# One decoder-like stack on one core: the within-chunk inverse on 32x32 blocks

## The chip, the cores and the metric

One core of one Trainium2 chip runs the whole program: three transformer-like blocks, one behind the other, on 256 tokens of width 2048, in fp32. The metric is the device time in microseconds; lower is better. The time before the change is 3284.51 us, the median of three runs (3284.24 to 3284.9).

## The reference, cut to what matters

The change lies in the first block, in its RWKV-7 time mixing: a recurrence over tokens for each of 16 heads, with a state of 64 x 64.

```python
def _rwkv7_mixer(h, p_r, p_k, p_v, ...):
    ...
    def step(state, inp):
        rt, wt, kt, vt, kkt, at = inp
        sa = jnp.einsum('bhvk,bhk->bhv', state, -kkt)
        state = (state * wt[:, :, None, :] + sa[..., None] * (kkt * at)[:, :, None, :]
                 + vt[..., :, None] * kt[..., None, :])
        yt = jnp.einsum('bhvk,bhk->bhv', state, rt)
        return state, yt
    ...
    _, y = lax.scan(step, state0, seq_major)
    ...

def first_block(x, ...):
    h = _rms_norm(x, pre_norm_g[l])
    proj = h @ w_in[l]
    p_r, p_k, p_v, z_r, q_a, k_a_att, v_a, z_a, m_r, m_a = jnp.split(proj, split_points, axis=-1)
    y_r = _rwkv7_mixer(h, p_r, p_k, p_v, ...) * jax.nn.silu(z_r)
    y_a = _chunk_band_attention(q_a, k_a_att, v_a, rel_bias[l]) * jax.nn.silu(z_a)
    ...
```

`reference` then feeds the result through `second_block` and `third_block`, which the change doesn't touch.

## The kernel before

**The main stream.** Nearly all of the time goes into products of the tokens with weight matrices. The weights are cut into slots, numbered q; SyncE loads them into `ring`, ScalarE and VectorE split each into a high and a low part (`w_parts`, L2647 and L2654), and TensorE multiplies (L2759 with the high part, L2763 with the low part; L2681 and L2687 in sections that stream wide). The results are sums in the PSUM tile `gp`. Each section (v1, qk1, rkv, gates, ...) is a run of slots.

**Work beside it.** Everything else (norms, attention, the recurrence) is written as `Thread`s: generators that issue some instructions of one engine and then yield a tick. `Beside.run(place)` is called at fixed places between the slots of the main stream and runs each generator as far as its ticks, by start, pace and the table `MOVED`, have come due. So the order of instructions on every engine is fixed when the program is built; each engine runs its own list in order and waits at semaphores. TensorE's part of the recurrence is `rwkv_tensor`; it runs in the gates section, at 0.28 slots a tick, between and within the slots' products.

**The recurrence.** The 256 tokens are taken in 4 chunks of 64. In a chunk the tokens depend on each other through a strictly triangular 64 x 64 matrix (`ab`, one for each head and chunk), and the kernel needs the inverse of identity minus it. 16 heads are taken as 8 pairs: the two heads of a pair stand in partitions 0 to 63 and 64 to 127 (`HS`), and two pairs, the "even" and the "odd" object in `rwkv`, are worked on together. A pass (`i` = 0 to 3) does one even and one odd pair; there are four passes.

**The inverse.** It is built by doubling. Level 0 inverts the diagonal blocks of 2. Level l, from 1 to 5, joins pairs of inverted blocks of 2^l into blocks of 2^(l+1). `xx[:, 0]` and `xx[:, 1]` hold the inverse so far and its transpose, for 4 chunks. GpSimd cuts out of `ab` the part that level l needs (`al`, by the mask `level[l]`): the off-diagonal quarters of the blocks of 2^(l+1). Up to level 4 these lie inside the two 32 x 32 blocks on the diagonal; at level 5 the only part that isn't zero is one 32 x 32 quarter. Then, for each of the two objects:

1. TensorE multiplies `al` with half of the columns of the transpose, the product y (L1391): for each of 4 chunks and each head one matmul of 64 rows, 64 weight columns and 32 streamed columns, 8 in all. The sums of one head go to the other head's partitions (`ACROSS`).
2. ScalarE copies y from PSUM to `yb` (L1241).
3. TensorE multiplies with the inverse (L1399, which the last level leaves out, and L1401): the second product.
4. VectorE adds the results into `xx` (L1165, L1169).

Product y is issued at tick t, the second product at t + 2; depending on the tick's place, products of the main stream stand between them or not. All these matmuls go through the helper `mm`, so that the trace shows them under its line, L1285, with the PSUM tile `sidep`. The names `high` and `low` in its rows are the memory areas that the operands lie in: blocks of the even object read `high` alone, those of the odd one `low` too.

Of the kernel before, what the change touches and what calls it, by code (L numbers as in the profile page):

```python
# [193 lines left out]
def build_kernel(nc, I, out_dram):  # L194
    ctx = ExitStack()
    with ctx:
# [790 lines left out]
        def block_columns(a, l, u):  # L987

            return a.rearrange("p c (b u w) -> p c b u w", u=2, w=1 << l)[:, :, :, u, :]
# [290 lines left out]
        def rwkv_tensor(pe):  # L1280
            HS = [slice(0, 64), slice(64, 128)]
            ACROSS = [(HS[0], HS[1]), (HS[1], HS[0])]

            def mm(out, lhs, rhs, start=True, stop=True):
                return pe.matmul(out, lhs, rhs, start=start, stop=stop, skip_group_check=True)  # L1285

            def crossed(rw, n):

                return HS[n ^ rw.th], HS[n]
# [16 lines left out]
            for i in range(4):  # L1306
# [9 lines left out]
                for rw in rwkv:  # L1316
# [5 lines left out]
                    for t in range(2):  # L1322
                        m = mm(rw.x[:, t * P:(t + 1) * P], t1[0:65, t * P:(t + 1) * P], w2p[0:65, j * P:(j + 1) * P])
# [57 lines left out]
                for l in range(1, 6):  # L1381
                    t = t0 + 14 + 4 * (l - 1)
                    yield t
                    for rw in rwkv:
                        if l == 1:
                            rw.ac.wait(pe, "bonus", i)
                        rw.po.wait(pe, f"al{l}", i)
                        rw.dv.wait(pe, "x0" if l == 1 else f"xx{l - 1}", i)
                        for c in range(4):
                            for s, o in ACROSS:  # L1390
                                m = mm(rw.x[o, c * 32:(c + 1) * 32], rw.al[s, l % 2, c, :], block_columns(rw.xx[s, 1], l, 0)[:, c])  # L1391
                        rw.pe_.did(m, f"y{l}")
                    yield t + 2
                    for rw in rwkv:
                        rw.ac.wait(pe, f"y{l}", i)
                        for c in range(4):
                            if l < 5:
                                for s, o in ACROSS:
                                    mm(rw.yk[s, c * 32:(c + 1) * 32], rw.xx[o, 0, c, :], block_columns(rw.yb[o], l, 0)[:, c])  # L1399
                            for s, o in ACROSS:  # L1400
                                m = mm(rw.x[o, 256 + c * 32:256 + (c + 1) * 32], rw.yb[o, c, :], block_columns(rw.xx[o, 0], l, 1)[:, c])  # L1401
                        rw.pe_.did(m, f"xx{l}")
                for c in range(4):
                    t = t0 + 34 + 6 * c
# [1437 lines left out]
```

## Time and profile before

| What | Value |
|---|---|
| Time, median of 3 runs | 3284.51 us (3284.24 to 3284.9) |
| Time of the profiled execution | 3285.42 us |
| Its span, first to last instruction | 3283.5 us |
| TensorE busy | 3258.8 us, 99% |
| VectorE, ScalarE, GpSimd busy | 65%, 46%, 11% |
| Granted TensorE clock | 0.998 of full speed |
| Mean HBM traffic | 180 GB/s |

Busy is the share of the span in which an engine has at least one instruction at work. Matmuls overlap, and their ends are modelled; the distance between the starts of two matmuls tells more than their durations. An fp32 matmul of `mm` stands in the trace as two records, each with its own weight load (engine PEld).

### The profile page before, as it was taken

What the parts mean: (1) busy time and instruction counts of PE and PEld (TensorE: products, weight loads), DVE (VectorE), ACT (ScalarE), POOL (GpSimd) and SP (SyncE); (2) the same over time, 40 slices, a digit from 0 to 9 for tenths busy, and PEclk for the clock granted to TensorE, in tenths of its full rate; (3) what the DMA queues carried; (4) which work ended last, traced back from release to release, by engine and by line L of the source; (5) the groups of instructions that cost most, each with busy time, mean ns of one, the idle gap of its engine ahead of it and who ended that gap; (6) DMA issues with size and microseconds to landing.
All of it is one profiled execution on the core that took longest, in us unless ns stands there. A gap on an engine that the chain in (4) does not pass through costs nothing.

```text
span 3283.5 us, 50845 instructions
## 1 busy us (share of the span) xinstructions
PE 3258.8 (99%) x21280; PEld 2829.2 (86%) x21280; DVE 2130.6 (65%) x2792; ACT 1509.9 (46%) x2047; POOL 358.6 (11%) x356
## 2 busy tenths in 40 slices
PE   9999999999999999999999999999999999999999
PEld 8888888888878888888888888888888888888887
DVE  6468666567487667776765556656778765456654
ACT  5355434344544455445443444444455544334443
POOL 3000233310102003211000000012000100000000
PEclk9999999999999999999999999999999999999999
DMA  7455434356546456555656556556555555556554
GB/s 247 152 181 180 146 131 132 129 168 227 181 138 211 161 179 225 173 180 189 195 181 201 187 179 197 195 172 196 181 174 167 188 186 203 193 182 197 197 193 154
DMA packets 533065, 594.98 MB, mean 181 GB/s; under 512 B 16773, under 2 KB 475365, under 8 KB 532326
## 3 DMA queue, kind: packets, MB, share of 16 engines
q1 hardware_dynamic: 532694, 591.48, 55.2%
q8 instruction: 169, 2.77, 0.3%
q14 instruction: 58, 0.48, 0.0%
q10 hardware_dynamic: 144, 0.26, 0.0%
HBM read 585.32 MB, written 6.32 MB: 180 GB/s over the span
## 4 chain that ended last, share of the span: by engine, by line
PE 96%; DVE 2%; ACT 1%; POOL 0%; issue 0%; DMA 0%; SPq 0%; POOLq 0%; ACTq 0%; DVEq 0%
PE gp L2759 49%; PE gp L2763 25%; PE gp L2681 10%; PE gp L2687 5%; PE sidep L1285 3%; DVE w_parts L2654 1%; PE sidep L1571 0%; PE sidep L1575 0%; PE sidep L1853 0%; DMA high<-x 0%; PE sidep L1991 0%; PE sidep L833 0%; PE sidep L834 0%; DVE x_parts L2500 0%; ACT w_parts L2647 0%
## 5 line engine op out<-in xcount | busy, mean ns | idle before, releaser
L2654 DVE TENSOR_TENSOR w_parts<-ring,w_parts 128x1024 fp32r<-128x1024 f32 x1084 | 1369.5, 1286 | 386.4 <-ACT w_parts L2647 384.1
L2647 ACT ACTIVATE w_parts<-ring 128x1024 fp32r<-128x1024 f32 x1084 | 1109.0, 1052 | 465.9 <-PE gp L2687 231.6
L2759 PE MATMUL gp<-x_parts,w_parts 128*128 128x512 f32 x5264 | 1306.3, 394 | 0.0
L2759 PEld LDWEIGHTS gp<-x_parts,w_parts 128*128 128x128 f32 x5264 | 956.2, 188 | 183.7 <-issue 2.6
L2763 PEld LDWEIGHTS gp<-x_parts,w_parts 128*128 128x128 f32 x5264 | 691.6, 191 | 38.8 <-issue 2.5
L2763 PE MATMUL gp<-x_parts,w_parts 128*128 128x256 f32 x5264 | 715.4, 284 | 0.4 <-DVE w_parts L2654 0.3
L2227 ACT ACTIVATE lo_half<-gp 128x512 f32<-128x512 f32 x221 | 132.1, 598 | 728.0 <-PE gp L2759 451.8
L2759 PE MATMUL gp<-ff_parts,w_parts 128*128 128x512 f32 x1792 | 430.5, 391 | 0.0
L2759 PEld LDWEIGHTS gp<-ff_parts,w_parts 128*128 128x128 f32 x1792 | 328.7, 188 | 63.2
L2346 DVE TENSOR_TENSOR stage<-gp,lo_half 128x512 f32<-128x512 f32 x168 | 116.0, 690 | 310.6 <-ACT lo_half L2227 308.5
L2681 PE MATMUL gp<-w_parts,ff_parts 128*128 128x512 f32 x1024 | 273.7, 389 | 0.0
L2763 PEld LDWEIGHTS gp<-ff_parts,w_parts 128*128 128x128 f32 x1792 | 230.9, 191 | 10.3 <-issue 1.0
L2763 PE MATMUL gp<-ff_parts,w_parts 128*128 128x256 f32 x1792 | 235.7, 283 | 0.0
L2681 PEld LDWEIGHTS gp<-w_parts,ff_parts 128*128 128x128 f32 x1024 | 192.2, 188 | 39.9
L658 POOL TENSOR_TENSOR low<-low 128x512 f32<-128x512 f32 (+1 forms) x38 | 59.6, 1575 | 1126.3 <-ACT low L649 655.3
L2681 PE MATMUL gp<-w_parts,x_parts 128*128 128x512 f32 x576 | 158.8, 398 | 3.7 <-issue 3.7
L2687 PE MATMUL gp<-w_parts,ff_parts 128*128 128x512 f32 x512 | 157.5, 389 | 0.0
L2681 PEld LDWEIGHTS gp<-w_parts,x_parts 128*128 128x128 f32 x576 | 107.5, 189 | 26.3 <-issue 4.3
L2243 ACT ACTIVATE ff_parts<-stage 128x512 fp32r<-128x512 f32 x64 | 40.5, 632 | 166.9 <-DVE stage L2383 166.9
L2687 PEld LDWEIGHTS gp<-w_parts,ff_parts 128*128 128x128 f32 x512 | 96.1, 188 | 19.9
L2346 DVE TENSOR_TENSOR high<-gp,lo_half 128x512 f32<-128x512 f32 x45 | 31.1, 690 | 109.3 <-ACT lo_half L2227 109.3
L2687 PE MATMUL gp<-w_parts,x_parts 128*128 128x512 f32 x288 | 91.1, 397 | 0.6 <-DVE w_parts L2654 0.6
(364 smaller groups left out, 1932.2 us busy)
## 6 DMA issues: line engine op xcount, KB each, us to landing
ring<-w_in SPq DMA_DIRECT2D x219, 1024.0 KB, 5.1
ring<-w_ff SPq DMA_DIRECT2D x128, 1024.0 KB, 5.8
ring<-w_up SPq DMA_DIRECT2D x64, 1024.0 KB, 5.9
ring<-w_down SPq DMA_DIRECT2D x64, 1024.0 KB, 5.0
ring<-w_out SPq DMA_DIRECT2D x48, 1024.0 KB, 5.5
ring<-w_branch_attn SPq DMA_DIRECT2D x8, 1024.0 KB, 5.5
ring<-w_branch_rwkv SPq DMA_DIRECT2D x8, 1024.0 KB, 5.6
gate_scratch<-stage SPq DMA_DIRECT2D x16, 256.0 KB, 2.2
```

The source lines that it names most:

```text
L658: m = pool.tensor_tensor(self.acc[k], self.acc[k], self.sq[b - 1][k], ALU.add)
L1285: return pe.matmul(out, lhs, rhs, start=start, stop=stop, skip_group_check=True)
L2227: act.activation(lo_half[:, k % 2], gp[:, k % 2, :, 1, :], ACT.Copy).then_inc(lo_copied, 1)
L2243: act.activation(ff_parts[:, 2 * b:2 * b + 2, 0, :], st, ACT.Copy).then_inc(ff_high_split, 1)
L2346: v.tensor_tensor(to, gp[:, k % 2, :, 0, :], lo_half[:, k % 2], ALU.add).then_inc(block_evacuated, 1)
L2647: act.activation(w_parts[:, q % PARTS, 0], ring[:, u % RING, SLOT * (q % 2):SLOT * (q % 2) + SLOT, :], ACT.Copy).then_inc(high_split, 1)
L2654: v.tensor_tensor(w_parts[:, q % PARTS, 1], ring[:, u % RING, SLOT * (q % 2):SLOT * (q % 2) + SLOT, :], w_parts[:, q % PARTS, 0].bitcast(F ...
L2681: pe.matmul(wide_sums(k, t), operand(s, b, s.chunks * n + c)[:, half, tokens], w[:, 0, c, :], start=(n == 0 and c == 0 and half == 0), sto ...
L2687: m = pe.matmul(wide_sums(k, t), operand(s, b, s.chunks * n + c)[:, 0, tokens], w[:, 1, c, :], start=False, stop=(n == s.slots - 1 and c = ...
L2759: return pe.matmul(gp[:, k % 2, j, :, :], w_parts[:, q % PARTS, 0, c, j * P:(j + 1) * P], operand(s, b, SLOT * n + c), start=(n == 0 and c ...
L2763: return pe.matmul(gp[:, k % 2, j, 0, :], w_parts[:, q % PARTS, 1, c, j * P:(j + 1) * P], operand(s, b, SLOT * n + c)[:, 0, :], start=Fals ...
```

## The change

Product y at levels 2 to 4 no longer multiplies the whole 64 x 64 `al` of a head; it multiplies its two diagonal 32 x 32 blocks, each with its own 16 columns. One matmul (64 rows, 64 weight columns, 32 streamed columns) becomes two (32 rows, 32 weight columns, 16 streamed columns). At level 5 both products multiply the one 32 x 32 quarter alone, with 32 streamed columns. Level 1, the part L1399 of the second product, the second product of levels 1 to 4 and all other engines' instructions stay as they are.

```diff
+            def half(s, b):
+                return slice(s.start + 32 * b, s.start + 32 * b + 32)
+
...
                         for c in range(4):
-                            for s, o in ACROSS:
-                                m = mm(rw.x[o, c * 32:(c + 1) * 32], rw.al[s, l % 2, c, :], block_columns(rw.xx[s, 1], l, 0)[:, c])
+                            if l == 1:
+                                for s, o in ACROSS:
+                                    m = mm(rw.x[o, c * 32:(c + 1) * 32], rw.al[s, l % 2, c, :], block_columns(rw.xx[s, 1], l, 0)[:, c])
+                            elif l < 5:
+                                for b in range(2):
+                                    for s, o in ACROSS:
+                                        m = mm(rw.x[half(o, b), c * 32 + b * 16:c * 32 + (b + 1) * 16],
+                                               rw.al[half(s, b), l % 2, c, b * 32:(b + 1) * 32],
+                                               block_columns(rw.xx[half(s, b), 1, :, b * 32:(b + 1) * 32], l, 0)[:, c])
+                            else:
+                                for s, o in ACROSS:
+                                    m = mm(rw.x[half(o, 1), c * 32:(c + 1) * 32], rw.al[half(s, 0), l % 2, c, 32:64],
+                                           rw.xx[half(s, 0), 1, c, 0:32])
                         rw.pe_.did(m, f"y{l}")
                     yield t + 2
...
                             for s, o in ACROSS:
-                                m = mm(rw.x[o, 256 + c * 32:256 + (c + 1) * 32], rw.yb[o, c, :], block_columns(rw.xx[o, 0], l, 1)[:, c])
+                                if l < 5:
+                                    m = mm(rw.x[o, 256 + c * 32:256 + (c + 1) * 32], rw.yb[o, c, :], block_columns(rw.xx[o, 0], l, 1)[:, c])
+                                else:
+                                    m = mm(rw.x[half(o, 0), 256 + c * 32:256 + (c + 1) * 32], rw.yb[half(o, 1), c, 0:32],
+                                           rw.xx[half(o, 1), 0, c, 32:64])
```

What stands in TensorE's program, first pass, level 2 and the start of level 3, before (each `mm` counts once here; `64x32` is rows by streamed columns of the result):

```order
L2763 MATMUL gp<-x_parts,w_parts 128x256 x8
L1285 MATMUL sidep<-high 64x32 x8
L1285 MATMUL sidep<-low 64x32 x8
L2759 MATMUL gp<-x_parts,w_parts 128x512 x8
L1285 MATMUL sidep<-high 64x32 x16
```

The same place after:

```order
L2781 MATMUL gp<-x_parts,w_parts 128x256 x8
L1285 MATMUL sidep<-high 32x16 x16
L1285 MATMUL sidep<-low 32x16 x16
L2777 MATMUL gp<-x_parts,w_parts 128x512 x8
L1285 MATMUL sidep<-high 64x32 x16
```

Nothing changes its place: the even and the odd block of product y hold 16 smaller matmuls each instead of 8, and a main product stands between them and the second product, as before. At level 3 of the same pass, and at eight other places, none stands between.

TensorE's program again, level 5 of the second pass, where y and the second product follow each other, before:

```order
L2763 MATMUL gp<-x_parts,w_parts 128x256 x8
L1285 MATMUL sidep<-high 64x32 x8
L1285 MATMUL sidep<-low 64x32 x8
L1285 MATMUL sidep<-high 64x32 x8
L1285 MATMUL sidep<-low,high 64x32 x8
L2759 MATMUL gp<-x_parts,w_parts 128x512 x8
```

The same place after:

```order
L2781 MATMUL gp<-x_parts,w_parts 128x256 x8
L1285 MATMUL sidep<-high 32x32 x8
L1285 MATMUL sidep<-low 32x32 x8
L1285 MATMUL sidep<-high 32x32 x8
L1285 MATMUL sidep<-low,high 32x32 x8
L2777 MATMUL gp<-x_parts,w_parts 128x512 x8
```

Here the counts stay and the matmuls are smaller.

## Rows read from the trace of the kernel before

**Rows 1.** The page, busy time: us, share of the span, instructions.

```profile
PE 3258.8 (99%) x21280; PEld 2829.2 (86%) x21280; DVE 2130.6 (65%) x2792; ACT 1509.9 (46%) x2047; POOL 358.6 (11%) x356
```

**Rows 2.** The page, chain that ended last, by engine.

```profile
PE 96%; DVE 2%; ACT 1%; POOL 0%; issue 0%; DMA 0%; SPq 0%; POOLq 0%; ACTq 0%; DVEq 0%
```

**Rows 3.** Busy time by stretch: PE, PEld, DVE, ACT, POOL, clock, DMA, GB/s.

```profile
380.00:720.00 340.00, 335.79 (x5031) 284.98 (x5030) 206.97 (x398) 138.43 (x263) 106.90 (x103) 1.00 0.40 131
```

**Rows 4.** TensorE's waits, 380 to 720 us: us, times, longest.

```profile
PE sidep L1285 <- DVE high L1188: 1.3, 3, 0.4
PE sidep L1285 <- issue: 1.1, 2, 0.9
...
```

**Rows 5.** Timeline, TensorE, level 2, first pass: start, us, what.

```profile
405.37 0.65 PE L1285 MATMUL sidep<-high 64*64 64x32 f32 x16
405.85 0.63 PE L1285 MATMUL sidep<-low 64*64 64x32 f32 x16
406.42 2.11 PE L2759 MATMUL gp<-x_parts,w_parts 128*128 128x512 f32 x8
```

**Rows 6.** Timeline, TensorE, odd object's second product of that level.

```profile
408.94 0.23 PE L1285 MATMUL sidep<-high,low 64*64 64x32 f32 x2
408.96 0.23 PE L1285 MATMUL sidep<-low,high 64*64 64x32 f32 x2
409.00 0.23 PE L1285 MATMUL sidep<-high,low 64*64 64x32 f32 x2
...
409.35 0.23 PE L1285 MATMUL sidep<-high,low 64*64 64x32 f32 x2
```

**Rows 7.** Timeline, TensorE, products of 64 streamed columns.

```profile
396.36 0.23 PE L1285 MATMUL sidep<-consts,high 64*64 64x64 f32 x2
...
396.42 0.22 PE L1285 MATMUL sidep<-consts,high 64*64 64x64 f32 x2
```

**Rows 8.** Timeline, TensorE, 128 weight columns with 2 streamed columns.

```profile
622.33 1.05 PE L1285 MATMUL sidep<-headones,high 128*128 128x2 f32 x8 [0.19 <-ACT high L1257]
623.24 0.96 PE L2763 MATMUL gp<-x_parts,w_parts 128*128 128x256 f32 x6
```

**Rows 9.** Timeline, matmuls and weight loads at the head of a block.

```profile
430.64 0.27 PE L1285 MATMUL sidep<-high 64*64 64x64 f32 x1
...
430.66 0.27 PE L1285 MATMUL sidep<-low 64*64 64x64 f32 x1
...
430.64 0.13 PEld L1285 LDWEIGHTS sidep<-high 64*64 64x64 f32 x1
...
430.66 0.13 PEld L1285 LDWEIGHTS sidep<-low 64*64 64x64 f32 x1
```

**Rows 10.** Timeline, TensorE, level 3, first pass.

```profile
410.66 0.66 PE L1285 MATMUL sidep<-high 64*64 64x32 f32 x16
411.15 0.63 PE L1285 MATMUL sidep<-low 64*64 64x32 f32 x16
411.69 0.67 PE L1285 MATMUL sidep<-high 64*64 64x32 f32 x32
```

**Rows 11.** Timeline, ScalarE, the copies of that level.

```profile
411.36 0.28 ACT L1241 ACTIVATE high<-sidep 128x128 f32<-128x128 f32 x1 [3.10 <-PE sidep L1285]
411.83 0.28 ACT L1241 ACTIVATE high<-sidep 128x128 f32<-128x128 f32 x1 [0.19 <-PE sidep L1285]
```

**Rows 12.** Timeline, TensorE, level 5, third pass.

```profile
587.80 0.66 PE L1285 MATMUL sidep<-high 64*64 64x32 f32 x16
...
588.83 0.66 PE L1285 MATMUL sidep<-high 64*64 64x32 f32 x16
589.32 0.63 PE L1285 MATMUL sidep<-low,high 64*64 64x32 f32 x16
589.88 0.96 PE L2759 MATMUL gp<-x_parts,w_parts 128*128 128x512 f32 x3
```

**Rows 13.** Timeline, ScalarE, the copies of that level.

```profile
588.50 0.28 ACT L1241 ACTIVATE high<-sidep 128x128 f32<-128x128 f32 x1 [2.80 <-PE sidep L1285]
588.97 0.28 ACT L1241 ACTIVATE high<-sidep 128x128 f32<-128x128 f32 x1 [0.19 <-PE sidep L1285]
```

## The prediction

> **What bounds the kernel now.** I read the page from the top. TensorE is busy 99% of the span [rows 1], and the chain of work that ended last is TensorE for 96% of it [rows 2]. That could still hide waits in the stretch that the change touches, so next comes the table of stages: from 380 to 720 us, where the recurrent inverse runs, TensorE is busy 335.79 of 340.00 us at a granted clock of 1.00, while VectorE has 206.97 and ScalarE 138.43 [rows 3]. The view of waits for the same stretch names only a few: the longest sum is 1.3 us for three waits on VectorE's L1188, the states of the chunks, which come after the inverse [rows 4]. TensorE runs its instructions in program order, and behind each block of the inverse stands a product of the main stream (gp) whose weights are there. So a nanosecond taken off TensorE's blocks comes off the end, unless TensorE then waits for the ScalarE copy between the two products of a level. That exception carries half of the sum.
>
> **What one block costs.** A product y of one level and one of the two threads ("even", "odd") is 8 matmuls, two records each in the trace: 16 records [rows 5]. The even block's first matmul starts at 405.37, the odd one's at 405.85; the next gp product starts at 406.42. The two matmuls of a pair sit in two different quarters of the array (upper rows to lower columns, and the reverse), so 16 records are 8 rounds of two, 0.46 to 0.48 us in all, 0.058 us a round. The second product of the level sits in four quarters: its rows show pairs starting at 408.94, 409.00 and so on to 409.35, seven rounds of four records in 0.41 us, again 0.058 [rows 6]. Four quarters take as long as two. So a round lasts as long as one quarter needs for its own weight load and matmul, and quarters don't hinder one another.
>
> What sets those 0.058 us? Not the streamed columns: with 64 columns (396.36 to 396.42) the round is 0.06 as well, as with 32 [rows 7]. Where 128 columns of weights serve only 2 streamed columns, eight records take 623.24 - 622.33 = 0.91 us, 0.11 each [rows 8]. Weights of 64 columns take 0.058, of 128 columns 0.11: the load of the weights, proportional to their columns, with a few ns on top. On that line 32 columns give 0.058 - (0.112 - 0.058)/2 = 0.031 us. No row shows weights of 32 columns, so this is bounded: above by 0.058 (nothing won by narrower weights), below by the rate at which records start. At the head of a block four matmuls start between 430.64 and 430.66 and four weight loads beside them in the same 0.02 us [rows 9]; four quarters then need 0.026, two 0.013. I take 0.031, since two row groups lie on the line and the starts leave room for it.
>
> **The change, part by part.** Only TensorE's program changes; the other engines' copies, masks and sums keep their places and sizes.
>
> Levels 2 to 4, product y: 8 matmuls (64 rows, 64 weight columns, 32 streamed) become 16 (32, 32, 16). They sit in four separate squares of 32 rows by 32 columns, each on its own strip of rows and of columns, so the block is still 8 rounds, now of four. From a block's start to its last matmul are 7 rounds: 7 x (0.058 - 0.031) = 0.19, less 0.013 for two more starts in the last round: 0.18 us saved. Two blocks in a row (15 rounds) save 15 x 0.027 - 0.013 = 0.39.
>
> How much of it reaches the end depends on what follows. In TensorE's order there are 4 passes x 3 levels = 12 such pairs of blocks. Three of them (levels 2 and 4 of the first pass, level 4 of the third) have gp products behind them, as in [rows 5], and save both blocks: 3 x 0.39 = 1.17 us. In the other nine the second product follows at once. There the chain is: even block ends at 410.66 + 0.66 = 411.32, ScalarE copies from 411.36 for 0.28, and the second product starts at 411.69 [rows 10, 11]. The odd block (411.15) lies under that copy, so its saving is lost; the even block's 0.18 stays: 9 x 0.18 = 1.6 us. The even thread's second product (0.46 us) is longer than the wait for the odd copy, so the odd one adds no wait.
>
> Level 5, product y: the 8 matmuls stay 8, with 32 rows, 32 weight columns and 32 streamed columns, in two squares. A round is 0.031. In the first pass gp products follow: 15 x 0.027 = 0.4 us. In the other three the even block alone counts: 7 x 0.027 = 0.19.
>
> Level 5, second product (also 8 matmuls, one kind only): in the first pass 0.4 us again. In the other three, as at 588.83 to 589.32 to 589.88 [rows 12], the odd block must wait for the odd copy. ScalarE's two copies take 0.28 each [rows 13] and will run back to back, so the odd block starts 0.28 after the even one instead of 0.49, and takes 7 x 0.031 + 0.03 = 0.25 to its last start instead of 0.41: 0.90 becomes 0.53, 0.37 saved. Level 5 in all: 0.8 + 3 x (0.19 + 0.37) = 2.5 us.
>
> Costed at nothing: the change between array layouts. A gap between the last start in the quarters and the next gp product is there now (odd block's last start at 405.85 + 0.63 - 0.22 = 406.26, gp at 406.42 [rows 5]) and stays. Between y and the second product of a level 2 to 4 there is a new one, but the ScalarE copy leaves TensorE about 0.3 us there, twice that gap. The 384 more records of matmuls are inside the rounds.
>
> Sum: 1.2 + 1.6 + 2.5 = 5.3, with rounding 5.2 us. From the profiled execution, 3285.42 us (span 3283.5 and 1.9 around it), that gives 3280.2. It was 0.9 above the median of the runs, 3284.51; from the median the forecast is **3279.3 us**, 0.16% faster. A measurement of this kernel can tell about 0.2%, 6.6 us, from no change: the forecast is a gain inside that.
>
> **The rivals.**
>
> *No floor gained (B).* Each matmul has a minimum that doesn't shrink with narrower weights. Then a round stays 0.058; a block of levels 2 to 4 pays two more starts, 12 x 0.015 = +0.2 us, and level 5 is as before: 3284.7. For it: no row shows a round below 0.058. Against it: in [rows 8] a record with 2 streamed columns takes twice the time of one with 32, so the weights decide and not a minimum per matmul. The Trainium skill, "TensorEngine Tiling (Array Packing)", section Instruction Overhead, says that a matmul has some 60 cycles of overhead, so that one streamed column costs as much as 60, and warns against taking a tiling factor from a dimension that is already small; levels 2 to 4 do just that (32 columns become 16, twice the matmuls). [Rows 7], 64 columns in the time of 32, agree with it as far as the streamed side goes; read alone it gives this rival's 3284.7.
>
> *Starts bind (C).* Loads and matmuls share the issue in the long run. Eight starts of 0.0066 us are 0.053 us a round of four, so levels 2 to 4 give only 9 x 0.02 + 3 x 0.06 = 0.4 us; level 5 with two squares keeps its 2.5. Total 2.9: 3281.6. For it: the densest stretch in [rows 6] has four pairs per 0.058 and no denser stretch of length is seen. Against it: [rows 9], where loads and matmuls start side by side.
>
> *Squares in turn (D), slower.* The four 32x32 squares don't load side by side, because two or all of them share a way into the array that the 64x64 quarters did not share. All four in turn are 4 x 0.031 = 0.124 us a round: an even and an odd block last 15 x 0.124 + 0.1 = 1.96 instead of 0.90, and now outlast the ScalarE copy. The second product starts 1.96 + 0.15 after the first load instead of 411.69 - 410.66 = 1.03: 9 x 1.08 + 3 x 1.06 = 12.9, and about 0.5 at level 5: 3297.9. It turns slower than before from a round of 0.058 on, and shows beyond 0.2% from about 0.093. For it: no row has matmuls on 32-row strips. Against it: four 64x64 quarters overlap fully [rows 6].
>
> *It reaches the end in part, or more.* If records on strips of 32 rows end sooner than the 0.23 us of [rows 6], by 0.02 say, each of the 12 waits for ScalarE begins that much earlier: 0.2 us more. With rounds at the lower bound everything together is 7 us: 3277.5.
>
> **How the numbers follow.** Forecast (A, round near 0.031): 0.58, 3278.5 to 3280.3 by itself. C: 0.20, 3280.3 to 3283. B: 0.12, 3284.7. D: 0.06. Better than the lower bound of the starts allows for most terms: 0.04. The range takes A, C and B: 3277.6 to 3284.9, and leaves D and a little below out. Faster by over 0.2% (below 3277.9) needs nearly the lower bound everywhere: 0.06. Slower by over 0.2% is D: 0.06. Within 0.2%: 0.88.
>
> **What would show it.** In the profile after: y blocks of levels 2 to 4 as 32 records that start about 0.25 us apart (even to odd) instead of 0.48; level 5's 16 records in 0.25 as well; in the nine adjacent places the second product still about 0.37 us behind the end of the even block, with TensorE idle there; and gp products elsewhere unchanged. Wrong if the blocks keep 0.46 us (B), if level 5 shrinks and levels 2 to 4 don't (C), if 32 records take near 1 us (D), or if the blocks shrink and the end doesn't move, which would mean that a wait elsewhere in the gates stage takes the time back.

## The result, and the profile after

The changed kernel takes 3292.2 us (median of 7 runs, 3288.11 to 3299.73), the kernel before 3284.9 beside it (7 runs, 3283.97 to 3286.27). The ratio is 1.0022, interval 1.0013 to 1.0032: slower by 0.2%, where 0.16% faster was forecast. In these runs the scatter has grown from 2 us to 12.

The page looks like that of before. TensorE is as busy [rows 1] and ends the chain as before [rows 2]; only the instructions are more. From its parts 1, 3 and 4, the busy times, the instruction transfers (queue, packets, MB, share) and the chain by engine:

```profile
PE 3260.8 (99%) x21664; PEld 2827.5 (86%) x21664; DVE 2131.3 (65%) x2792; ACT 1510.1 (46%) x2047; POOL 359.2 (11%) x356
...
q8 instruction: 172, 2.82, 0.3%
...
PE 97%; DVE 1%; ACT 1%; issue 1%; POOL 0%; DMA 0%; SPq 0%; POOLq 0%; ACTq 0%; DVEq 0%
```

Half a percent in a share is 16 us, so the page can't settle it. I went to the blocks first. First pass, level 2, as in [rows 5] (start, duration, what):

```profile
405.68 0.44 PE L1285 MATMUL sidep<-high 32*32 32x16 f32 x32
405.95 0.45 PE L1285 MATMUL sidep<-low 32*32 32x16 f32 x32
406.33 0.97 PE L2777 MATMUL gp<-x_parts,w_parts 128*128 128x512 f32 x3
```

The even block lasts 0.27 us instead of 0.48, and block start to main product is 0.65 instead of 1.05: 0.40 saved where 0.39 was forecast. The saving is there. So something else takes it and more, and the stretch from 380 to 720 us must show it. By pieces of it (columns as in [rows 3]):

```profile
380.00:410.00 30.00, 28.92 (x562) 25.15 (x561) 19.80 (x34) 13.28 (x28) 12.91 (x12) 1.00 0.40 131
410.00:440.00 30.00, 27.08 (x458) 21.74 (x459) 11.51 (x25) 8.19 (x16) 4.06 (x5) 0.77 0.32 108
440.00:550.00 110.00, 108.24 (x1666) 91.11 (x1667) 68.08 (x133) 45.44 (x87) 38.79 (x33) 1.00 0.43 140
...
580.00:600.00 20.00, 18.13 (x465) 14.97 (x454) 9.44 (x19) 7.27 (x15) 6.46 (x7) 0.91 0.36 118
...
660.00:680.00 20.00, 17.51 (x384) 14.98 (x384) 8.94 (x17) 6.44 (x13) 7.63 (x8) 0.91 0.37 122
```

Two things stand here that [rows 3] doesn't have. TensorE idles more: 2.9 us in the second row, 1.9 and 2.5 in the last two. And its granted clock, 1.00 all through before, is 0.77, 0.91 and 0.91. A mean of 0.77 over 30 us is 2 x 0.23 x 30 = 13.8 us at 1.2 GHz instead of 2.4; the others make 3.6 each, 21 us together (20.5 by the trace's own records of the clock: 13.7, 3.4 and 3.4). The waits of the same stretch, against [rows 4]:

```profile
PE sidep L1285 <- issue: 4.8, 3, 2.8
PE gp L2777 <- issue: 2.3, 1, 2.3
PE sidep L1285 <- DVE high L1188: 1.3, 3, 0.4
```

"issue" is idle time in which TensorE waited for nothing that the profile shows. It has grown from 1.1 us to 7.1, in four stops. The longest one, in the timeline of the first pass, level 3, odd object's second product:

```profile
412.09 0.14 PEld L1285 LDWEIGHTS sidep<-low,high 64*64 64x64 f32 x1
412.10 0.23 PE L1285 MATMUL sidep<-high,low 64*64 64x32 f32 x2
412.12 0.22 PE L1285 MATMUL sidep<-low,high 64*64 64x32 f32 x1
...
415.11 0.13 PEld L1285 LDWEIGHTS sidep<-low,high 64*64 64x64 f32 x1 [2.88 <-issue]
...
415.57 1.97 PE L2777 MATMUL gp<-x_parts,w_parts 128*128 128x512 f32 x4
```

In the middle of a block, between two like matmuls with no semaphore between them, 2.99 us pass from one matmul's start to the next one's. (The lengths of stops in the text go from start to start; the views and the table below count the idle time alone, which is 0.2 to 0.4 us less.) Behind it the main products take 0.49 us each (1.97 for 4) instead of 0.26 (2.11 for 8 in [rows 5]): the clock has fallen. It isn't in a 32x32 square, and one of the four is in the main products themselves (third column: engine):

```profile
664.76 0.96 PE L2777 MATMUL gp<-x_parts,w_parts 128*128 128x512 f32 x3
667.98 0.77 PE L2777 MATMUL gp<-x_parts,w_parts 128*128 128x512 f32 x2 [2.25 <-issue]
```

What the four have in common is their number. Counting TensorE's records (loads, matmuls, semaphore waits) from the program's start, they stand before record 5825, 8129, 11201 and 13761: each leaves 193 when divided by 256. So do the two short stops of the kernel before. And 44,034 records in 172 instruction packets of 16 KB, by the page's q8 row, are 256 a packet. The stops stand at the borders between fetched blocks of instructions. (The one other long idle time put down to issue, 3.7 us near 906 us before and 915 after, leaves 126; it stands in both kernels alike.) The transfers during the long stop (busy share and GB/s in 40 slices of 0.075 us; queues as above):

```profile
DMA  5321101111800000000020000000000000000000
GB/s 178 109 96 55 55 27 55 55 55 41 246 14 0 0 0 0 0 0 0 0 109 0 0 0 0 0 0 0 0 0 0 0 0 0 0 0 0 0 0 0
...
q1 hardware_dynamic: 66, 0.06, 5.6%
q8 instruction: 1, 0.02, 2.0%
```

One instruction packet moves at 412.9 us, and then the DMA engines have next to nothing to do; TensorE goes on 2.2 us after the packet began. During the stop there was room for more. But the packet began 3.7 us after TensorE had crossed the border before (409.17 us), and those 3.7 us were full. For each of the four stops, the stretch from the border before to the start of the next instruction packet, and the one from there to where TensorE goes on (columns as in [rows 3]; the last but one is DMA's busy share):

```profile
409.17:412.91 3.74, 3.04 (x142) 2.66 (x134) 2.65 (x7) 1.50 (x3) 1.42 (x2) 1.00 0.81 267
412.91:415.11 2.20, 0.00 (x1) 0.00 (x1) 0.00 (x0) 0.00 (x0) 0.00 (x0) 1.00 0.04 12
490.94:491.82 0.88, 0.88 (x66) 0.88 (x64) 0.20 (x1) 0.81 (x2) 0.88 (x2) 1.00 1.01 355
491.82:494.27 2.45, 1.95 (x83) 1.69 (x76) 1.95 (x5) 0.69 (x2) 0.20 (x1) 1.00 0.10 35
580.55:582.91 2.36, 2.36 (x115) 2.18 (x110) 1.84 (x5) 0.97 (x2) 0.92 (x2) 1.00 0.96 329
582.91:585.20 2.29, 0.67 (x48) 0.46 (x37) 2.00 (x2) 1.04 (x3) 2.10 (x2) 1.00 0.04 12
662.87:665.61 2.74, 2.62 (x132) 2.30 (x132) 2.35 (x7) 1.50 (x3) 2.20 (x3) 1.00 1.01 342
665.61:667.98 2.37, 0.12 (x2) 0.00 (x1) 1.48 (x1) 0.00 (x0) 2.37 (x2) 1.00 0.06 18
```

Each time the DMA engines were busy (0.81 to 1.01, with q1, the queue of the weights) until the packet began, and nearly idle behind it; and each time TensorE went on 2.2 to 2.45 us after the packet's start. The fourteen kernels below have 36 stops in all from 380 to 730 us, and each ends 2.16 to 2.55 us after an instruction packet began; none of their 579 borders between 380 and 720 us was crossed sooner than 2.16 us after its packet's start. Of the packets that began more than 1.25 us behind a border, 147 of 190 had the weights' queue busy for 75% or more of that time; of those that began 0.2 to 1.25 us behind it, 39 of 224. So a stop is what is left of two terms when the work between two borders is taken off: the packet's late start, mostly behind transfers of weights, and some 2.3 us from there. That the weights hold the packet up is read from the traces; no run varied them.

Theory S, with which the experiments began: the added instructions outrun the fetch, TensorE stops at a border, and after a long stop its clock is granted at 1.2 GHz for a while. In the profiled execution, one of the slower ones (3294.97 us), the terms are 6.0 us more idle, 20.5 us at half clock, 5.5 us of savings (below), and a span that grew by 9.6. The rivals were Q (the 32x32 squares by themselves make TensorE stop or its clock fall), later called N, and V (scatter).

### The profile page after: what moved, and what is told of

Read it like the earlier page. It is cut to its first block, busy times and chain, and to the rows that moved or that the text cites. A ratio compares the mean times of both kernels' runs of the same rounds, so it can differ in the third digit from the quotient of the medians.

```text
span 3293.1 us, 51613 instructions
## 1 busy us (share of the span) xinstructions
PE 3260.8 (99%) x21664; PEld 2827.5 (86%) x21664; DVE 2131.3 (65%) x2792; ACT 1510.1 (46%) x2047; POOL 359.2 (11%) x356
## 4 chain that ended last, share of the span: by engine, by line
PE 97%; DVE 1%; ACT 1%; issue 1%; POOL 0%; DMA 0%; SPq 0%; POOLq 0%; ACTq 0%; DVEq 0%
PE gp L2777 49%; PE gp L2781 25%; PE gp L2699 11%; PE gp L2705 5%; PE sidep L1285 3%; DVE w_parts L2672 0%; PE sidep L1589 0%; PE sidep L1593 0%; DMA high<-x 0%; PE sidep L1871 0%; PE sidep L2009 0%; PE sidep L834 0%; PE sidep L833 0%; ACT w_parts L2665 0%; PE sidep L960 0%
```

## The experiments

All were timed against the kernel before on the same chip (medians there 3284.9 to 3286.4 us). "Stops" is the idle time put down to issue from 380 to 730 us, "1.2 GHz" the time at that level there, both in the profiled execution; "rate" is TensorE's records per us in a block of product y at levels 2 to 4 (before: 16 matmuls and 16 loads in 0.48 us). The profiled execution is a single one for each kernel, and it need not be the median one. Level 5's edits are in changed, the kernels named l5, after_slow, after_apart and after_shift64; not in l24_only, twin_quarters2, split_columns and the kernels named before.

| Kernel | Records added | Rate | Stops us | 1.2 GHz us | Median us | Ratio |
|---|---|---|---|---|---|---|
| before | 0 | 67 | 1.1 | 0 | | 1 |
| changed | 768 | 237 | 7.1 | 20.5 | 3292.2 | 1.0022 (1.0013 to 1.0032) |
| l5_only | 0 | 67 | 1.1 | 0 | 3282.67 | 0.9993 (0.9984 to 1.0002) |
| l24_only | 768 | 237 | 8.1 | 6.8 | 3296.43 | 1.003 (1.0021 to 1.004) |
| after_slow | 768 | 133 | 6.2 | 6.8 | 3290.34 | 1.0014 (1.0005 to 1.0023) |
| twin_quarters2 | 768 | 133 | 6.9 | 3.4 | 3295.78 | 1.0032 (1.002 to 1.0045) |
| split_columns | 768 | 67 | 1.3 | 0 | 3296.78 | 1.0037 (1.0023 to 1.0051) |
| before_pause | 0 | 67 | 0.3 | 13.7 | 3295.03 | 1.0025 (1.0016 to 1.0034) |
| after_apart | 768 | 237 | 4.7 | 3.4 | 3286.15 | 1.0007 (0.9998 to 1.0016) |
| l5_apart | 0 | 67 | 0 | 0 | 3283.76 | 0.9994 (0.9985 to 1.0003) |
| before_shift152 | 64 waits | 67 | 0.2 | 0 | 3282.88 | 0.9991 (0.9982 to 0.9999) |
| before_late152 | 152 waits | 67 | 0 | 0 | 3282.98 | 0.9993 (0.9984 to 1.0002) |
| after_shift64 | 768, 32 waits | 237 | 7.8 | 13.7 | 3295.59 | 1.0027 (1.0017 to 1.0037) |
| l5_shift | 64 waits | 67 | 0.7 | 0 | 3280.75 | 0.9984 (0.9975 to 0.9993) |

**The change in two halves.** l5_only keeps the kernel before at levels 2 to 4:

```diff
-                            if l == 1:
+                            if l < 5:
                                 for s, o in ACROSS:
                                     m = mm(rw.x[o, c * 32:(c + 1) * 32], rw.al[s, l % 2, c, :], block_columns(rw.xx[s, 1], l, 0)[:, c])
-                            elif l < 5:
-                                for b in range(2):
...
                             else:
```

> Level 5's edits alone; levels 2 to 4 as before, so TensorE's program has as many instructions as before, 384 of its records on 32x32 quarters. Theory S (the added instructions outrun the instruction fetch: TensorE stands still at a border of 256 instructions, and after a long stop its clock is granted at 1.2 GHz for a while): no new stop, granted clock 1.00 throughout 380 to 720 us, and level 5's saving of 2.5 us is seen: ratio 0.9992 (0.9987 to 0.9997), little scatter. Rival Q (matmuls on 32x32 quarters by themselves let the clock fall, few rows and columns at work): clock falls behind level 5's blocks (about 463, 545, 586 and 668 us), ratio 1.001 or more. Rival V (the 7 us were scatter or the state of a run): no difference between this and the whole change, both near 1.000.

l24_only is the other half: level 5 as before, y at levels 2 to 4 as changed.

> Levels 2 to 4 alone, with the 768 added records of TensorE; level 5 as before. Theory S: stops of 1 to 3 us without a wait inside or behind the small matmuls, each at the same remainder (193 of 256) of TensorE's recorded instructions, 5 us or more in sum, and stretches at half clock behind the long ones; ratio 1.0025 (1.001 to 1.004), with more scatter than the kernel before. Rival Q: clock falls also where no stop is, at blocks of levels 2 to 4, and none at level 5; the same ratio, but the time lies in half-clock stretches alone. Rival V: 0.9992 to 1.000.

Level 5 alone gave what S said: no new stop, a clock of 1.00, and a median 2.5 us lower, though the interval of its ratio still reaches 1. Third pass, against [rows 12]:

```profile
586.70 0.44 PE L1285 MATMUL sidep<-high 32*32 32x32 f32 x16
586.98 0.42 PE L1285 MATMUL sidep<-low 32*32 32x32 f32 x16
587.52 0.44 PE L1285 MATMUL sidep<-high 32*32 32x32 f32 x16
587.79 0.42 PE L1285 MATMUL sidep<-low,high 32*32 32x32 f32 x16
588.14 1.66 PE L2771 MATMUL gp<-x_parts,w_parts 128*128 128x512 f32 x6
```

2.08 us from the first block to the main product became 1.44, with 32x32 squares throughout and the clock at 1.00. All of the loss is in levels 2 to 4, with 11.3 us: its stops in the view of waits are

```profile
PE sidep L1285 <- issue: 5.8, 4, 2.6
PE gp L2772 <- issue: 2.3, 1, 2.3
```

at the records of the changed kernel and one more (11457), each at remainder 193. V is out.

**Is it the count, the squares or the rate?** Three kernels with exactly the change's 768 added records in y of levels 2 to 4. split_columns has no square: each matmul is written as two halves of 16 streamed columns, on the same 64x64 weights.

```diff
-                            for s, o in ACROSS:
-                                m = mm(rw.x[o, c * 32:(c + 1) * 32], rw.al[s, l % 2, c, :], block_columns(rw.xx[s, 1], l, 0)[:, c])
+                            for b in range(2 if 2 <= l < 5 else 1):
+                                n = 16 if 2 <= l < 5 else 32
+                                for s, o in ACROSS:
+                                    m = mm(rw.x[o, c * 32 + b * n:c * 32 + (b + 1) * n], rw.al[s, l % 2, c, :],
+                                           block_columns(rw.xx[s, 1, :, 2 * b * n:2 * (b + 1) * n], l, 0)[:, c])
```

> The kernel before with product y of levels 2 to 4 written as twice as many matmuls, but on whole 64x64 quarters: each matmul of 64 rows, 64 weight columns and 32 streamed columns becomes two with the same weights and 16 streamed columns each. That adds exactly the instructions that the change adds (384 matmul records with their weight loads) and has no 32x32 square; a block takes 0.93 us instead of 0.46, and by that alone 7 to 11 us are added (3 pairs by 0.93, 9 by 0.46 to 0.9). Theory S: a run of dense matmuls gets longer at the same rate of instructions, so more borders of 256 fall into it: stops without a wait at remainder 193, 3 to 7 us in sum, and a half-clock stretch behind one of them is likely; ratio 1.004 to 1.008. Rival Q (only 32x32 squares do it): no stop beyond the two of the kernel before, clock 1.00 from 380 to 720 us: ratio 1.002 to 1.0034.

The blocks doubled (start, duration, what):

```profile
405.26 1.11 PE L1285 MATMUL sidep<-high 64*64 64x16 f32 x32
406.21 1.09 PE L1285 MATMUL sidep<-low 64*64 64x16 f32 x32
407.23 0.96 PE L2762 MATMUL gp<-x_parts,w_parts 128*128 128x512 f32 x3
```

Each of the twelve pairs of blocks costs 0.92 us more, 11.0 in all, and that is the 10.9 measured. The stops stayed at 1.3 us, not the 3 to 7 expected of S. So the count alone does little: S as first stated fell. Either the squares do it, or more records in the same time. after_slow keeps the squares and the count and takes the speed away:

```diff
+                                        w = 1 << l
+                                        cols = block_columns(rw.xx[half(s, b), 1, :, b * 32:(b + 1) * 32], l, 0)[:, c:c + 1]
-                                        m = mm(rw.x[half(o, b), c * 32 + b * 16:c * 32 + (b + 1) * 16],
+                                        m = mm(rw.x[half(o, b)].rearrange("p (k c b n) -> p k c b n", k=4, c=4, b=2)[:, :, c, b],
                                                rw.al[half(s, b), l % 2, c, b * 32:(b + 1) * 32],
-                                               block_columns(rw.xx[half(s, b), 1, :, b * 32:(b + 1) * 32], l, 0)[:, c])
+                                               cols.to_broadcast([32, 4, 16 // w, w]))
```

> The whole change with each 32x32 square of levels 2 to 4 streaming its 16 columns four times over, into PSUM columns that nothing reads: the same squares, the same number of instructions, at the same places, only slower. In the kernel before 64 streamed columns took a round of 0.06 us; if that holds here, a block of levels 2 to 4 takes some 0.46 us again, as before the change. Theory S, as the run with split columns left it (not the added instructions as such, but more of them in less time outrun the fetch): stops at remainder 193 of 2 us or less in sum, no half-clock stretch from 380 to 720 us, the time that of level 5's edits alone: ratio 0.9993 (0.9985 to 1.0005). Rival N (the number of instructions or the squares themselves): stops of some 8 us and half-clock stretches as in the changed kernel, without the 2.85 us that it saves in levels 2 to 4: ratio 1.003. If a round stays at 0.031, the run is the changed kernel again and tells nothing.

The even block took 0.48 us again (405.27 to 405.75), but the stops hardly shrank, 6.2 us instead of the 2 expected, the clock fell twice, and the ratio missed the forecast too. That left N open, since these are still squares; and the rate, 133 against 67, is still double. twin_quarters2 decides: 64x64 quarters only, the two idle ones working along.

```diff
+                            if 2 <= l < 5:
+                                for s in HS:
+                                    mm(rw.yk[s, 128 + c * 32:128 + (c + 1) * 32], rw.al[s, l % 2, c, :], block_columns(rw.xx[s, 1], l, 0)[:, c])
                             for s, o in ACROSS:
```

> The kernel before, no 32x32 square in it; in product y of levels 2 to 4 the two quarters of the array that y leaves idle get the same matmuls again, into PSUM columns of another bank that nothing reads. That adds exactly the change's 384 matmul records with their weight loads, at the same places of the program, so that the borders of 256 instructions stand where they stand in the changed kernel; four quarters take a round of 0.058 us as two do (rows 6), so a block keeps its 0.46 us. The run with the squares streaming four times over had the same count in the same time, on 32x32 squares, and stops of 7.5 us. Theory S (more instructions in the same time outrun the fetch, whatever their shape): stops at remainder 193 of 5 to 8 us in sum, near 412, 580 to 585 and 662 us, a half-clock stretch of 3.4 us or more behind one of them: ratio 1.0018 (1.001 to 1.003). Rival N (32x32 squares): the two short stops of the kernel before, 1.5 us in sum, clock 1.00: ratio 1.0000 to 1.0003.

The blocks keep 0.48 us, and the stops are back (the ratio, 1.0032, lies just above the forecast's range), at records 5825, 11201, 11457 and 13761, as in after_slow. From the timeline:

```profile
410.86 0.67 PE L1285 MATMUL sidep<-high 64*64 64x32 f32 x32
411.34 0.65 PE L1285 MATMUL sidep<-low 64*64 64x32 f32 x32
411.92 0.67 PE L1285 MATMUL sidep<-high 64*64 64x32 f32 x32
...
412.60 0.22 PE L1285 MATMUL sidep<-low,high 64*64 64x32 f32 x1
414.38 0.24 PE L1285 MATMUL sidep<-low,high 64*64 64x32 f32 x1 [1.57 <-issue]
```

and from its waits and its stretches (the fall of the clock is behind the stop at 585 us):

```profile
PE sidep L1285 <- issue: 4.8, 3, 1.8
PE gp L2762 <- issue: 2.1, 1, 2.1
```

```profile
380.00:580.00 200.00, 196.32 (x3332) 167.05 (x3331) 123.44 (x233) 80.61 (x161) 72.60 (x70) 1.00 0.41 132
580.00:600.00 20.00, 16.86 (x318) 14.53 (x317) 5.94 (x14) 5.24 (x11) 4.26 (x5) 0.91 0.24 78
```

N is out: squares aren't needed. With 768 records added the stops jump with the rate, from 1.3 us at 67 a us to 6.2 and 6.9 at 133; doubling the rate again adds little (6.2 to 7.1 with level 5's edits, 6.9 to 8.1 without). The rate counts by the time that it leaves between two borders: the change's records fit into less of it than the packet needs.

**The clock by itself.** before_pause lets TensorE stand still without touching its program. ScalarE comes late with one copy, in the first pass, level 3:

```diff
+PAUSE = 11
...
+                        if l == 3 and i == 0 and not self.th:
+                            for n in range(PAUSE):
+                                act.activation(paused_to[:, 0:1], ident[:, 0:1], ACT.Copy).then_inc(paused, 1)
+                                act.wait_ge(paused, n + 1)
```

> The kernel before, no 32x32 square and no added TensorE instruction; ScalarE does 11 one-column copies, each waiting for the last, ahead of its copy of the even y of level 3 in the first pass, so that TensorE stands still there for some 2.5 to 3 us (11 by 0.19 and the waits between) at 411 us, where the changed kernel has its stop of 2.99 us. Theory S with the clock as its consequence: the granted clock falls to 1.2 GHz within some microseconds behind the wait, for 3.4 us or a multiple; time up by the wait and half of the slow stretch, 2.7 + 1.7 = 4.4 us at least, 9.5 at most: ratio 1.0013 to 1.003. Rival Q (small squares make the clock fall, not the standing still): the wait alone, 2.7 us, clock 1.00: ratio 1.0008.

The wait (timeline), and the stretches:

```profile
411.27 0.63 PE L1292 MATMUL sidep<-low 64*64 64x32 f32 x16
414.39 0.42 PE L1292 MATMUL sidep<-high 64*64 64x32 f32 x14 [2.49 <-ACT high L1248]
```

```profile
410.00:440.00 30.00, 27.51 (x389) 22.90 (x387) 10.72 (x23) 10.30 (x27) 4.05 (x5) 0.77 0.31 107
440.00:720.00 280.00, 277.63 (x4074) 235.00 (x4074) 169.12 (x335) 115.74 (x217) 90.35 (x86) 1.00 0.40 131
```

A wait of 2.5 us between small matmuls, and the clock is 0.77 over the same 30 us as in the changed kernel: 13.8 us at 1.2 GHz. The span grew by 7.6 (3291.1 against 3283.5); 2.5 are the wait, 0.8 came back from stops that this run didn't have, so the slow stretch cost 5.9 us, 0.43 for each of its microseconds, more than twice the wait. By that price the changed kernel's 20.5 us cost 8.8, and 8.8 + 6.0 - 5.5 = 9.3 against 9.6 measured. The price comes from one pair of profiled executions, so the agreement is good to a microsecond or two.

**Moving the borders.** Waits that are long satisfied, put into TensorE's program long before the recurrence, shift what lies where between the borders. Not all of those that I wrote were kept: 32 of 64 here.

```diff
                     side.run(q)
+                    if 16 <= q < 80:
+                        pe.wait_ge(high_split, 1)
```

> The whole change, with 64 waits that are long satisfied put into TensorE's program, one a slot in slots 16 to 79, long before the recurrence: the borders of 256 instructions fall 64 instructions earlier in the same program. The waits themselves cost nothing that shows (TensorE's queue is full there). Theory S: the four stops at 411.8, 493.3, 583.2 and 665.0 us go or move; what stops there are again stand at remainder 193 of 256 with the added waits counted; with the spacing of the shifted borders I estimate stops of 6 us in sum instead of 8, and another pattern of half-clock stretches; the time moves by 1 to 8 us, most likely down: ratio 1.001 (0.9985 to 1.003). Rival Q: stops and clock falls stay at their places in the program and the ratio stays 1.0022. Rival V: the time stays and nothing is at 193.

Four stops stand before the same record numbers as in the changed kernel, the waits counted: 32 instructions earlier in the program, the last of them now between small matmuls and no longer in the main products. A fifth is new (13505). That is S's mark and not Q's. But the stops came to 7.8 us, not 6, and the time did not fall, as I had thought more likely (1.0027 against 1.0022, with overlapping intervals).

before_shift152 is the kernel before with such waits in slots 2 to 101, of which 64 were kept:

> The kernel before, not one 32x32 square in it, with 152 long satisfied waits in TensorE's slots 2 to 101: the borders fall 152 instructions earlier. Theory S: the two short stops of the kernel before (0.39 us at 486.2, 1.15 us at 577.1) move to other places at remainder 193 and grow, 2 to 6 us in sum by the spacing of the shifted borders; where one is over 1.5 us the clock may fall behind it: ratio 1.0005 to 1.003. Rivals Q and V: no stop at new places, no clock fall, ratio 1.000.

The stop of 1.15 us at 577 is gone and 0.2 us is left: 2.2 us faster by the medians, with no work changed. The interval of the ratio ends at 0.9999, and the idle time that went is 0.9 us; where the rest comes from is not shown. The sign was wrong, as the borders lay 64 and not 152 earlier. before_late152 mended that: four waits a slot (on `low_split` and `unit_loaded`) in slots 8 to 83, which leave two instructions each.

> What before_shift152 was meant to be: the kernel before with 152 long satisfied waits in TensorE's program (2 to a slot in slots 8 to 83, all of them kept), so that the borders of 256 instructions lie 152 earlier from there on. No matmul is added, moved or changed. With the starts of the kernel before, four pairs of borders are then 3.55 to 3.7 us apart (none under 3.9 before). Theory S: stops at remainder 193 of 2 to 6.5 us in sum instead of 1.5, at places where the kernel before has none (at 10 to 11 us in sum and a half-clock stretch the most): ratio 1.0005 to 1.003. Rival V (waits cost nothing, borders mean nothing): ratio 1.000, no stop at 193.

A second miss, and one that stands: no stop at all, though borders lie 3.57 us apart there (408.4 to 412.0). So the distance between borders doesn't decide alone: the packet for the second of them began at 407.2, ahead of the first. In the changed kernel 2.94 us of work between two borders met a packet that began late, 3.7 us behind the first, when the weights ahead of it were through. What else sets a packet's start, which can lie over 3 us ahead of a border as well, stays open.

**Room between the blocks.** after_apart lets main products stand between any two pairs of blocks; l5_apart is the same order with level 5's edits alone.

```diff
+class Apart(float):
+    pass
...
                 tick, n = next(g, None), n + 1
+                if isinstance(tick, Apart):
+                    break
...
-                    yield t
+                    yield Apart(t)
...
-                    yield t + 2
+                    yield Apart(t + 2)
```

> The whole change, all its instructions, with one rule more in the order of TensorE's program: at every level product y and the second product, and the next level's y, never stand at the same place, so that a run of main products is always between two pairs of blocks. Theory S (dense runs of small matmuls outrun the fetch): more time passes between the borders of 256 instructions there, the stops shrink to under half of the 8 us, and the clock falls at one place at most; then the savings come through, those of the odd blocks and the waits for ScalarE (9 by 0.3) with them: ratio 0.9975 (0.9965 to 0.999), unless VectorE or ScalarE comes late at the new places, which would show as waits on VectorE's L1165 and L1169 at 1 us or more each. Rival Q (the squares themselves): clock falls as in the changed kernel, 1.001 or more.

> Level 5's edits alone, in the order of after_apart: tells what the order gives by itself. Theory S: no stop over 1 us at remainder 193; the waits for ScalarE go (12 by 0.3, less 0.15 for each of the changes between block and main products), on top of level 5's saving: ratio 0.9985 (0.998 to 0.9993); after_apart lies below it by up to 4.7 us if its stops are gone, above it by as much as its stops and slow stretches take. Rival V: no difference between the two and none to the kernel before.

The whole change gained some 5 us by it (ratio 1.0007 after 1.0022) and is about where the kernel before is. The stops fell from 7.1 to 4.7 us, the time at 1.2 GHz from 20.5 to 3.4: the direction of S, but neither the half nor the ratio of 0.9975 that it forecast. The order gives nothing by itself. I had counted 0.3 us of waiting for ScalarE at each place, but the odd block fills most of that; in l5_only the odd block starts at 411.49 and the second product at 412.03, one block later. Each place instead has one more change between small and main products; that this takes up the little that is left is likely, not shown.

**Better than both.** l5_shift is l5_only with the waits of before_shift152:

> Level 5's edits alone and the same added waits as in before_shift152, of which the trace showed 64 in TensorE's program (2 to a slot and repeats fall away), so that the borders of 256 instructions lie 64 earlier. There the two stops of the kernel before were gone, with 2.2 us. Theory S (stops are the instruction fetch's, and go with the borders' places): the stop of 1.15 us that level 5's edits alone still show near 576 us goes too, no stop at remainder 193, clock 1.00 in 380 to 720 us; the two savings add, 2.4 + 1.9: ratio 0.9987 (0.9981 to 0.9993). Rival V (scatter): 0.9995 or more. Rival Q (32x32 squares): a fall of the clock in the stretch, 0.9995 or more.

3280.75 us, all 11 runs from 3280.11 to 3281.99, the interval (0.9975 to 0.9993) below 1. The stop at 576 us is gone; a shorter one came near 413:

```profile
PE sidep L1285 <- issue: 0.7, 2, 0.4
```

The two savings add. The gain from the waits hangs on where the borders happen to fall, and the next edit of the program undoes it.

## Why the prediction was wrong

The step that failed is this: "The 384 more records of matmuls are inside the rounds", costed at nothing. They are inside the rounds in TensorE's array, but each record and its load are also instructions that must have arrived. 64 of them in 0.27 us, where 32 took 0.48, cost 6.0 us of stops and some 9 us of slow clock in the profiled execution. The last of the prediction's signs came, blocks that shrink and an end that doesn't move, though not through another engine. No rival had the cause; D, the slower one, was about the array and would have shown as long blocks.

The steps before it held.

- The round of 0.031 us: blocks of 0.27 instead of 0.48 us at levels 2 to 4, and 0.28 from even to odd at level 5. B (no floor gained) and C (starts bind) are out. A round lasts 0.032 us in both (from record to record within a block), though one streams 16 columns and the other 32, so the narrower weights brought the gain, as forecast, and the fewer columns nothing. The Trainium skill ("TensorEngine Tiling (Array Packing)", Instruction Overhead) says that a matmul has some 60 cycles of overhead, so that one streamed column costs as much as 60, and warns against taking a tiling factor from a dimension that is already small; the trace agrees on the columns, while B's time, which the prediction gives for that rule read alone, is out. The warning came true by another way, the rate of instructions.
- Non-adjacent places: 0.395 us measured (0.39 forecast). Adjacent places: 0.185 to 0.188 at the five that neither a stop nor the slow clock touches (0.18). Level 5: 0.43 twice in the first pass (0.40), then 0.54, 0.64 and 0.64 (0.56). Taken over all places that is 3 x 0.395 + 9 x 0.186 + 2 x 0.43 + 0.54 + 2 x 0.64 = 5.5 us, against 5.3.
- "A nanosecond taken off TensorE's blocks comes off the end": true in l5_only, and false as soon as its own instructions come late.

The warning stood in [rows 4]: "issue: 1.1, 2, 0.9", two stops inside small matmuls that no semaphore explained. I read past it, since it was small. Both stand at borders too, 2.2 us behind the start of a packet that came late: the instruction stream already ran short there, and twice the records of product y in half the time left it less room.

What stays open: the fetch itself was not varied, only what it feeds. That its packets are what TensorE waits for rests on the remainder of 193 in each of the 36 stops and on the 2.16 to 2.55 us between the packet's start and each stop's end; that weights delay the packets rests on the DMA shares above. The Trainium skill ("Runtime: NRT & Kernel Launch", Instruction fetch mechanics) says that instructions come in blocks of 256 by 16 KiB, the next fetched while the current one runs, and that crossing a border is mostly hidden. The first half agrees with 256 records a packet here; the second holds at most borders here, and not at those behind dense small matmuls, which cost up to 2.99 us.

## What to carry to other kernels

Splitting matmuls to save array time also raises the rate of instructions; before it is costed at nothing, look for idle time put down to "issue" in the stretch, and count records per microsecond. Then look at the instruction queue's packets, and at what the DMA engines do between a border and the packet's start: here the stops came where a burst of weights met a short stretch between two borders. A stop of 2 to 3 us on TensorE can cost far more than itself (2.5 us of waiting and 5.9 of slow clock in before_pause), since the clock behind it is granted at 1.2 GHz for a while. Prefer the edits that make matmuls smaller without making them more: here level 5 alone keeps its savings.

## What the runs showed of the hardware that I had not expected

- A wait of 2.5 us made the clock fall for 13.8 us in before_pause; in other runs it fell for 3.4 us, and behind the stop of 0.68 us in the changed kernel, and behind twin_quarters2's of 2.47 at 664 us, not at all. The length differs from run to run, and the scatter of 12 us goes with it: of the changed kernel's seven runs the fastest has a mean granted clock of 0.997, the slowest, 3299.73 us, one of 0.993.
- Four 32x32 squares work side by side with rounds of 0.032 us (from record to record within the blocks), as fast as two at level 5.
- Waits that do nothing took away the stop of 1.15 us at 577 us, by moving the borders between blocks of 256 instructions.
- At the changed kernel's four stops the instruction packet began 0.9 to 3.7 us behind a border, with the DMA engines busy on weights until then; in all fourteen kernels TensorE crossed into a packet's instructions 2.16 us after the packet's start at the earliest.
